# Block-2 attention outputs: the high part moves from VectorE to ScalarE

**Profile.** How to read it: one execution, slowest core, us unless ns; L and a number is a source line. 1 busy time by engine, 2 the same in 40 slices (tenths; PEclk the granted TensorE clock), 3 DMA queues, 4 the chain that set the end, 5 groups by cost and what they waited for, 6 DMA issues and landing times. The chain is left out here.

```text
span 2617.5 us, 33506 instructions
## 1 busy us (share of the span) xinstructions
PE 2461.9 (94%) x12467; PEld 1964.7 (75%) x12467; DVE 1269.1 (48%) x2381; ACT 955.1 (36%) x1491; POOL 1244.5 (48%) x1606
## 2 busy tenths in 40 slices
PE   5899899999999999989999999999888899999998
PEld 4688667888888778867788887887565567788887
DVE  6884543353245568554333224246688954512211
ACT  5233343332222433233333222244336664523322
POOL 5443334656556544433465555556333333455553
PEclk9999899999999999989999999999988999999999
DMA  4232222332222232221233222222220001233232
GB/s 144 74 90 69 61 69 77 105 114 97 97 97 93 93 98 78 69 69 61 73 104 121 97 97 89 97 90 90 91 85 19 1 17 57 81 104 97 90 96 89
DMA packets 80290, 218.61 MB, mean 84 GB/s; under 512 B 15744, under 2 KB 25344, under 8 KB 79616
## 3 DMA queue, kind: packets, MB, share of 16 engines
q1 hardware_dynamic: 60912, 200.96, 23.6%
q10 hardware_dynamic: 19216, 15.51, 2.1%
HBM read 207.78 MB, written 2.10 MB: 80 GB/s over the span
## 5 line engine op out<-in xcount | busy, mean ns | idle before, releaser
L888 POOL TENSOR_TENSOR w_lo<-w_raw,w_hi 128x256 fp32r<-128x256 f32 x1494 | 1173.1, 816 | 1237.4 <-ACT w_hi L1445 1237.4
L948 PE MATMUL psG<-h_hi,w_hi 128*128 128x512 f32 x1880 | 755.3, 402 | 24.6 <-POOL w_lo L888 21.2
L949 PE MATMUL psG<-h_lo,w_hi 128*128 128x512 f32 x1880 | 740.2, 394 | 0.0
L950 PE MATMUL psG<-h_hi,w_lo 128*128 128x512 f32 x1880 | 739.2, 393 | 0.0
L1445 ACT ACTIVATE w_hi<-w_raw 128x1024 fp32r<-128x1024 f32 (+4 forms) x417 | 403.9, 969 | 512.9 <-PE psG L950 498.9
L948 PEld LDWEIGHTS psG<-h_hi,w_hi 128*128 128x128 f32 x1880 | 358.7, 191 | 114.0 <-issue 34.1
L950 PEld LDWEIGHTS psG<-h_hi,w_lo 128*128 128x128 f32 x1880 | 357.8, 190 | 76.4
L949 PEld LDWEIGHTS psG<-h_lo,w_hi 128*128 128x128 f32 x1880 | 358.6, 191 | 75.2 <-issue 2.9
L948 PE MATMUL psG<-m_hi,w_hi 128*128 128x512 f32 x800 | 311.6, 390 | 1.1 <-DVE m_lo L1905 1.1
L950 PE MATMUL psG<-m_hi,w_lo 128*128 128x512 f32 x800 | 311.3, 389 | 0.0
L949 PE MATMUL psG<-m_lo,w_hi 128*128 128x512 f32 x800 | 311.2, 389 | 0.0
(11 more groups left out here) (341 smaller groups left out, 2749.6 us busy)
## 6 DMA issues: line engine op xcount, KB each, us to landing
w_raw<-wstream SPq DMA_DIRECT2D x327, 512.0 KB, 3.3
w_raw<-wstream SPq DMA_DIRECT2D x64, 256.0 KB, 2.6
w_raw<-wstream SPq DMA_DIRECT2D x16, 384.0 KB, 3.0
work_b<-work_b ACTq DMA_DIRECT2D x16, 256.0 KB, 3.6
work_b<-cmpw ACTq DMA_DIRECT2D x2, 2048.0 KB, 8.0
x<-xT SPq DMA_DIRECT2D x4, 512.0 KB, 6.3
small_work<-ssmp ACTq DMA_DIRECT2D x8, 256.0 KB, 4.0
outT<-x SPq DMA_DIRECT2D x1, 2048.0 KB, 6.3
```

The source lines that it names most:

```text
L888: ins = pool.tensor_tensor(lo[:, c], w[:, c], hi[:, c].bitcast(F32), ALU.subtract)
L948: pe.matmul(out, whi, hi, start=(k == 0), stop=False)
L949: pe.matmul(out, whi, lo, start=False, stop=False)
L950: ins = pe.matmul(out, wlo, hi, start=False, stop=(k == K - 1))
```

**Starting point.**

| | us |
|---|---|
| median of 3 runs (lowest to highest) | 2622.34 (2617.87 to 2625.3) |
| time of the profiled execution | 2619.32 |
| its span in the trace | 2617.5 |
| PE busy over the span | 2461.9 (94%) |
| DVE busy | 1269.1 (48%) |
| ACT busy | 955.1 (36%) |
| POOL busy | 1244.5 (48%) |
| 2030 to 2060 us: PE, DVE, ACT busy of 30 | 25.73, 27.38, 21.90 |
| 2110 to 2136 us: PE, DVE, ACT busy of 26 | 22.08, 18.38, 20.22 |

**Task.**

```python
s = jnp.einsum('bqhd,bqkd->bhqk', qd, kg).astype(jnp.float32) * ATTN_SCALE
p = _masked_softmax(s, (sel <= t[None, :, None])[:, None])
o_dsa = jnp.einsum('bhqk,bqkd->bqhd', p.astype(vg.dtype), vg)
...
o_nsa = o_cmp * gt[..., 0:1] + o_slc * gt[..., 1:2] + o_win * gt[..., 2:3]
return jnp.concatenate([o_dsa.reshape(B, Q_BLOCK, -1), o_nsa.reshape(B, Q_BLOCK, -1)], axis=-1)
...
return o @ w_out
```

**Modification.** The high part of each output of block 2 is made by ScalarE with a copy from `psO`, in round i for unit i-2, ahead of its copy of unit i. It signals a new semaphore, for which VectorE waits in place of the product's; VectorE then subtracts as before. Attention of block 1 (`sw`) and of the memory (`x`) is untouched.

```diff
+        s_oh = sem("attn_out_high")
...
+        def out_tile(u):
+
+            return u["j"] if u["kind"] == "dsa" else 4 + u["j"]
...
-            def attention(us, side=None):
+            def out_high(u):
+                if u["last"]:
+                    q = slice(u["b"] * P, (u["b"] + 1) * P)
+                    act.wait_ge(s_pv, u["v"] + 1)
+                    act.activation(Hh[:, out_tile(u), q], psO[:, 0:P], ACT.Copy).then_inc(s_oh, 1)
+
+            def attention(us):
                 la = ahead(us[0])
                 for u in us[:la]:
                     unit_exp(u)
                 for i, u in enumerate(us):
-                    if side:
-                        side(i)
+                    if i >= 2:
+                        out_high(us[i - 2])
                     unit_copy(u)
                     if i + la < len(us):
                         unit_exp(us[i + la])
+                out_high(us[-2])
+                out_high(us[-1])
...
                 kind, b, j = u["kind"], u["b"], u["j"]
-                dve.wait_ge(s_pv, u["v"] + 1)
+                if kind in ("sw", "x"):
+                    dve.wait_ge(s_pv, u["v"] + 1)
                 q = slice(b * P, (b + 1) * P)
...
-                hi, lo, t = {"sw": (Bh, Bl, j), "dsa": (Hh, Hl, j)}.get(kind, (Hh, Hl, 4 + j))
-                do(dve.tensor_copy(hi[:, t, q], psO[:, 0:P]))
+                if kind == "sw":
+                    hi, lo, t = Bh, Bl, j
+                    do(dve.tensor_copy(hi[:, t, q], psO[:, 0:P]))
+                else:
+                    hi, lo, t = Hh, Hl, out_tile(u)
+                    dve.wait_ge(s_oh, u["group"] - units2[0]["group"] + 1)
                 tt(lo[:, t, q], psO[:, 0:P], hi[:, t, q].bitcast(F32), ALU.subtract, s_oe)
```

**Forecast.** VectorE was taken to set the pace in most of block 2's attention, with the change closing a loop with ScalarE. Terms of +9, +3 and +11 us gave +23 on a 2617.5 us span; likeliest 2645 us, range 2633 to 2656.

**Outcome.** Run time went up by 0.8%.

| | before | changed |
|---|---|---|
| median, us (4 runs each, timed together) | 2623.82 | 2642.25 |
| lowest to highest, us | 2617.87 to 2627.33 | 2640.82 to 2646.3 |
| profiled execution, us | 2619.32 | 2641.04 |

The ratio is 1.008, with a 95% interval of 1.0066 to 1.0094, that is 18.4 us between the medians and 21.7 us between the two profiled executions.

What follows compares the result with a forecast made beforehand.

Steps and rivals of the forecast that it cites:

- The mechanism: Block 2 attention: VectorE waits for a high part queued behind ScalarE's newest exponentials, closing a loop; +23 us in all.
- The length of the loop: Block 2 attention, 384 keys: maximum 1.36, exponentials 1.64, high part 0.3, subtraction 0.33, handovers 0.15; 3.8 us against 2.24.
- The number of units under the loop: Late in block 2's attention: seven maxima, three of 384 keys at +1.5 us, four of 256 at about +1.0; together +9.
- The first `dsa` block: First selected-key block of block 2's attention: four outputs, held by TensorE at about 3.2 us before, give +3 us.
- The sixteen window outputs: Block 2's window attention: a pair goes from 5.5 to 6.3 us with 384 keys, 3.9 to 4.5 with 128; +11.
- The removed casts: VectorE, block 2 attention: 32 casts gone, 10.4 us with gaps, perhaps 6 us where it limits; included in the sums.
- The forecast's own other side: Block 2 attention: selection work and queues hide the wait, only removed casts count; about 2617 us; faster 0.04, same 0.06.

**Why the prediction was right, and where a term was off.**

The forecast was 2645 us, 23 us more, with 0.90 on slower. Measured were 2642.25 us against 2623.82.

**The mechanism: right.** The forecast said that VectorE would wait for a high part that ScalarE makes only behind its newest exponentials, and so close a loop of maximum, exponentials, high part, subtraction and next maximum. In the trace of the changed kernel VectorE waits 41.1 us for the high part, where before it waited 5.6 us for the products, and ScalarE 32.9 us for the statistics, up from 14.8. The main cause of the slower kernel is this wait for a high part that stands behind the newest exponentials in ScalarE's queue. With the wait alone, and both parts still made by VectorE, the kernel took 2645.8 us (ratio 1.0087 to the kernel before); with the same copies on ScalarE, but put ahead of the exponentials, it took 2619.44 us (ratio 0.9993).

The Trainium skill says in "Trainium Architecture — The Big Picture", section "What this means for kernel authors", that the engines run in parallel and that one doesn't block another unless a semaphore is put between them. The trace agrees: here a semaphore whose sender stands behind 1.64 us of exponentials makes its waiter wait for them too, 1.94 us in a round whose maximum has 384 keys.

**The length of the loop: right.** For one round of maximum, exponentials, high part and subtraction 3.8 us were forecast with 384 keys, and about 1.0 us more than before with 256; 3.83 us were measured, and 3.35 us where a round took 2.24 us on average before. The estimate of 0.3 us for the high part stands against 0.278 us measured.

**The number of units under the loop: one short.** Seven maxima late in the stage were counted, three of them with 384 keys and four with 256, for +9 us (the terms as given, 1.5 and about 1.0 us, make 8.5). It is eight, four of each size: the last output of the `nsa` blocks is also followed by a maximum of 384 keys, and the next high part stands behind its exponentials. The eight rounds grew by 10.76 us; 8.5 and one more term of 1.5 us make 10.0.

**The first `dsa` block: too dear.** For its four outputs +3 us were forecast, because its rounds were taken as held by TensorE at about 3.2 us. They took 15.11 us before (3.8 a round) and 15.62 us after, +0.51. In the trace before, it is VectorE that fills these rounds, with the selection and the work of the compressed unit, and it idles only 0.21 us in them. With the change it waits 2.10 us there for high parts, but 1.3 us of casts are gone, so little is left. This is the term with the largest error, 2.5 us too much. It explains part of why the forecast of +23 us lay above the 18.4 us between the medians; the two profiled executions, on which these sums rest, lie 21.7 us apart.

**The sixteen window outputs: right.** For the outputs of the window attention, which end only every second unit, +11 us were forecast and +10.5 measured (3.84 for the four with 512 keys, 6.65 for the other twelve). The last four outputs of the stage then gave back 0.66 us.

**The removed casts: less than thought.** About 6 us of the 10.4 us were thought to lie where VectorE is the limit. With the high part ahead of the exponentials the stretch from the first output to the last shrank by only 2.6 us: 3.5 us were gained up to the twentieth output, and 0.9 us lost in the last twelve. No run took the casts away without adding copies on ScalarE, so what they are worth alone stays open.

**The rivals.** One was ScalarE's load. With 30 more copies of the same size at the same place on ScalarE, and nobody waiting for them, the kernel took 2627.5 us (ratio 1.0018). The other was the single output bank `psO`, which TensorE can't refill until VectorE has made the low part. With VectorE's maximum moved ahead of its subtraction in the changed kernel, TensorE waited 18.2 us for the bank, nearly the 19.4 us of the changed kernel, and the kernel took 2629.54 us (ratio 1.0029); so waits of that size for the bank come with at most that rest. The forecast's own other side, that the wait would stay hidden and only the removed casts count, at about 2617 us, did not come.

The Trainium skill advises in "Perfetto Trace Analysis", section "Identifying the Most-Contended Engine", to optimise the engine with the highest occupancy first. Between 2030 and 2060 us that was VectorE, busy 27.38 of 30 us; between 2110 and 2136 us, where most of the late rounds ran before the change, it was busy 18.38 of 26 us, less than ScalarE with 20.22. VectorE's busy time did fall, from 1269.1 to 1260.4 us over the span, and the kernel became slower; here the measurement decides, and the place in the queue outweighed the occupancy.

**What to carry to other kernels.**

Before moving a step to a less busy engine, write down what stands ahead of it in that engine's queue, and what the engine that waits for it does next. If the first depends on the second, the run-ahead between the two engines is gone, and their times add up as they did here (3.83 us a round in place of 2.24). Put such a step ahead of the work that needs the newest data, or let the waiter issue its next independent step first: here the first moved the kernel from a ratio of 1.008 to 0.9993, the second to 1.0029.

**What the runs showed of the hardware.**

- A 128x128 copy from PSUM took 0.278 us on ScalarE and 0.291 us as a cast on VectorE, so no speed was bought. The next ScalarE copy started 0.17 us after the high part (2128.86 after 2128.69), so the two overlap by 0.11 us. The Trainium skill gives in "ScalarE: Activation LUTs", section "What ACT_TABLE_LOAD costs", 186 ns and 0.833 ns an element for such an instruction, with an overlap of about 93 ns back to back; an estimate from it for 128 columns is 293 ns, and the trace has 278.
- From the end of the maximum on VectorE to the start of the exponentials on ScalarE were 0.09 us, and from the end of the high part back to VectorE 0.10 us. Of the 3.83 us of a round the handovers were the small part, the exponentials with 1.64 us the largest.
- TensorE's granted clock fell most in the kernel with the wait alone. Between 1998 and 2165 us the mean granted clock was 0.98 in the kernel before, 0.97 in the changed one and 0.92 in that kernel. There TensorE was busy 2.66 of 4 us from 2126 to 2130 us, and from 2130 to 2142 us the clock was 0.50, the lower of its two levels (1.2 GHz). It had fallen earlier too: TensorE was busy 1.99 of 4 us from 2070 to 2074 us, and for the next 4 us the mean clock was 0.61; an interval between two outputs there took 9.09 us, against 7.68 in the changed kernel. This is one profile of each; the lower clock may be part of why the kernel with the wait alone was some 3 us slower than the changed one; that was not isolated.
